# Moving the decoding convolution and the first difference on VectorE's instruction stream

## The diff under test

`decode_conv` is split. The product with the taps runs in VectorE's stream after `spread_done(0)`, the sum and the bias after `spread_done(1)`; the first partial sums of the layer norm move from item 1 to item 2. The product is now written in place over `glu_s`, so it waits until the stores of `out_conf` have ended. ScalarE's first `outer_products` no longer waits for the convolution. `difference(0)` moves from just ahead of the loop over the items to just behind the copies of `chd` and `htok`, ahead of `scale_x(0)`.

```diff
             def outer_products(i):
                 act.wait_ge(b_loaded[i // 2 % 2], 16 * (i // 4 + 1))
-                if i == 0:
-                    act.wait_ge(conv_s_done, 1)
...
             def decode_conv():
                 dve.wait_ge(glu_ready, KD)
-                prod_s = scratch[:, 6200:6200 + KD * KC * NSM]
+                dve.wait_ge(out_conf, 32)
+                prod_s = scratch[:, 14336:14336 + KD * KC * NSM]
                 link(v.tensor_tensor(prod_s.rearrange("p (a b) -> p a b", b=NSM),
                                      glu_s.rearrange("p j k b -> p (j k) b"),
                                      cw.unsqueeze(2).to_broadcast([P, KD * KC, NSM]), ALU.mult))
+
+            def decode_conv_sum():
+
+                prod_s = scratch[:, 14336:14336 + KD * KC * NSM]
                 link(v.tensor_reduce(cat[:, 0:KD, NPR:T], ...
                 v.tensor_tensor(cat[:, 0:KD, NPR:T], cat[:, 0:KD, NPR:T], ...
...
             decode_conv_x()
-            decode_conv()
 
             dve.wait_ge(htok_psum, 1)
...
+            difference(0)
             scale_x(0)
             scale_x(1)
...
-            difference(0)
             for i in range(2 * NG):
...
+                if i == 0:
+                    decode_conv()
                 if i == 1:
+                    decode_conv_sum()
+                if i == 2:
                     dve.wait_ge(proj_evac, POS["c", 5, 0] + 1)
                     dve.wait_ge(conv_s_done, 1)
                     link(v.tensor_tensor(ln_part, cat[:, 0:3, :], cat[:, 3:6, :], ALU.add))
```

More of the change, by code:

```diff
@@ L1551, in scale_x, with difference @@
                 ins.then_inc(xtok_ready, 1)
+            def difference(i):
+                c, gr = divmod(i, NG)
+                dve.wait_ge(acs_loaded[i % NACS], NACS_BASE[i % NACS] + 16 * (i // NACS + 1))
+                if i >= 2:
+                    dve.wait_ge(y_psum, i - 1)
+                for r in range(4):
+                    hd = 4 * gr + r
+                    ins = v.tensor_scalar(mexp[:, i % 2, r, :], acs[i % NACS][:, r, :],
+                                          htok[:, 4 + c, hd:hd + 1], 0.0, ALU.add, ALU.min)
+                ins.then_inc(dif_ready, 1)
+            difference(0)
             scale_x(0)
@@ L1590, in take @@
                 ins.then_inc(y_ready, 1)
[L1592 to L1602, removed]
             def decode(i):
```

## The computation

```python
cconv, new_cbuf = causal_dwconv(glu, cbuf, conf_dw_w, conf_dw_b)
a_out = jax.nn.silu(layernorm(cconv, conf_ln_g, conf_ln_b))
...
at = jnp.moveaxis(d * a_neg.reshape(G, R), 2, -1)
acs = jnp.cumsum(at, axis=-1)
lmat = jnp.exp(segsum(at))
xdt = x * d[..., None]
cb = jnp.einsum('bclgn,bcsgn->bcgls', cc, bb)
y_diag = jnp.einsum('bcgls,bcgrls,bcsgrp->bclgrp', cb, lmat, xdt)
```

## The kernel as it stood

| what | before |
|---|---|
| time, median of 3 runs (range) | 547.87 us (547.24 to 548.41) |
| profiled execution: its time / its span | 549.05 us / 547.3 us |
| TensorE (PE) busy | 516.4 us, 94% |
| VectorE (DVE) busy | 238.8 us, 44% |
| ScalarE (ACT) busy | 163.6 us, 30% |
| GpSimd (POOL) busy | 86.4 us, 16% |
| mean granted TensorE clock | 0.992 |
| data moved by DMA | 162.06 MB, mean 296 GB/s |

### Its profile

How to read it: one execution, slowest core, us unless ns; L and a number is a source line. 1 busy time by engine, 2 the same in 40 slices (tenths; PEclk the granted TensorE clock), 3 DMA queues, 4 the chain that set the end, 5 groups by cost and what they waited for, 6 DMA issues and landing times.

```text
span 547.3 us, 7196 instructions
## 1 busy us (share of the span) xinstructions
PE 516.4 (94%) x2667; PEld 336.6 (61%) x2667; DVE 238.8 (44%) x696; ACT 163.6 (30%) x384; POOL 86.4 (16%) x106
## 2 busy tenths in 40 slices
PE   4999999999899899989899899999999999979993
PEld 3788888886676688878764335353443535335882
DVE  1799897663766964522442003031121303013643
ACT  3211311014348789522422111020201010104433
POOL 5001061802414334530000100000000000000000
PEclk9999999999899999999999999999999999999997
DMA  8933334497896989799648999999999999998002
GB/s 335 296 138 135 146 147 150 137 266 232 229 303 202 355 277 416 260 410 422 261 154 300 400 414 418 418 416 423 413 422 418 417 417 422 418 414 364 2 1 79
DMA packets 37714, 162.06 MB, mean 296 GB/s; under 512 B 6557, under 2 KB 13533, under 8 KB 23472
## 3 DMA queue, kind: packets, MB, share of 16 engines
q1 hardware_dynamic: 27216, 140.28, 66.6%
q0 software_dynamic: 5920, 18.96, 9.7%
q10 hardware_dynamic: 4544, 2.37, 1.7%
HBM read 155.06 MB, written 8.84 MB: 299 GB/s over the span
## 4 chain that ended last, share of the span: by engine, by line
PE 71%; SPq 12%; DVE 5%; DMA 4%; ACT 2%; issue 2%; POOL 2%; DVEq 0%; POOLq 0%; ACTq 0%
PE ps L1053 23%; SPq L452 12%; PE ps L1317 11%; PE ps L1157 10%; PE ps L1348 6%; PE ps L1393 5%; DMA ea<-in_w_moe 4%; PE ps L1297 3%; PE ps L1220 1%; PE ps L1262 1%; PE ps L1020 1%; POOL ring L588 1%; PE ps L1255 1%; DVE cat L1477 1%; PE ps L1044 1%
## 5 line engine op out<-in xcount | busy, mean ns | idle before, releaser
L1053 PE MATMUL ps<-u,ring 128*128 128x264 f32 x640 | 143.9, 386 | 0.0
L1053 PEld LDWEIGHTS ps<-u,ring 128*128 128x128 f32 x640 | 121.4, 190 | 21.5 <-issue 0.8
L1317 PE MATMUL ps<-ring,xraw 128*64 128x512 f32 x328 | 82.7, 593 | 1.0 <-DMA ring<-in_w_moe 1.0
L1847 DVE TENSOR_TENSOR xraw<-xraw,ps 128x512 f32<-128x512 f32 x8 | 5.5, 687 | 152.1 <-PE ps L1317 152.1
L1157 PE MATMUL ps<-cat,ring 128*128 128x264 f32 x256 | 58.0, 387 | 1.5 <-DVE cat L1691 1.5
L1317 PEld LDWEIGHTS ps<-ring,xraw 128*64 128x64 f32 x328 | 27.5, 137 | 46.7 <-issue 42.6
L1157 PEld LDWEIGHTS ps<-cat,ring 128*128 128x128 f32 x256 | 48.4, 190 | 10.6 <-DVE cat L1691 1.9
L1348 PE MATMUL ps<-ring,xraw 128*64 128x512 f32 x176 | 50.0, 596 | 0.7 <-ACT xraw L963 0.7
L689 POOL DMA_INDIRECT xbc<-u_rows,slot_tok x8 | 8.0, 1000 | 215.8 <-DVE slot_tok L1844 215.8
L611 POOL TENSOR_TENSOR glu<-asg 128x256 f32<-128x256 f32 x8 | 21.4, 2669 | 95.2 <-ACT asg L762 95.2
L1839 DVE TENSOR_TENSOR h<-h,ps 128x264 f32<-128x264 f32 x64 | 27.2, 428 | 11.7 <-PE ps L1297 11.1
(11 more groups left out here) (333 smaller groups left out, 687.3 us busy)
## 6 DMA issues: line engine op xcount, KB each, us to landing
ring<-in_w_moe SPq DMA_DIRECT2D x63, 1024.0 KB, 19.8
ring<-in_w_in SPq DMA_DIRECT2D x20, 1024.0 KB, 5.5
ring<-in_w_out SPq DMA_DIRECT2D x8, 1024.0 KB, 8.1
cat<-in_w_moe SPq DMA_DIRECT2D x5, 1024.0 KB, 24.5
u<-in_w_moe SPq DMA_DIRECT2D x5, 1024.0 KB, 19.3
xbc<-in_w_moe SPq DMA_DIRECT2D x5, 1024.0 KB, 21.5
hs<-in_w_moe SPq DMA_DIRECT2D x6, 768.0 KB, 19.1
ring<-in_state_s POOLq DMA_DIRECT2D x8, 512.0 KB, 10.5
```

Source lines behind the costliest of these rows:

```text
L1053: ins = mm(ps[:, BANK[n], 0:T], wv[:, k, q * P:(q + 1) * P], u[:, k, :], start=(k == 0), stop=(k == KD - 1))
L1317: ins = mm(ps[e * CAP:(e + 1) * CAP, gu, :], xg[:, 4 * hf + k, e * CAP:(e + 1) * CAP], quarter(j, k), start=(hf == 0 and k == 0), stop=(hf ...
```

## Timing with the edit

New time over old: 1.0081, so slower.

The changed kernel is slower: 552.73 us, the median of 20 runs, against 547.69 us for the kernel before (20 runs). The ratio is 1.0081, with a 95% interval of 1.006 to 1.0101. Its times lie between 547.02 and 555.07 us, those of before between 546.10 and 553.29 us, where all but one are under 549.5 us.

The account below looks back on a forecast made before the run. TensorE was taken to wait for VectorE between 132 and 149 us; the scaling, now behind the first difference's broadcast, delays the chunk products: 547.87 + 2.6 = 550.5 us. Predicted 550.4 us, range 548.3 to 551.8 us.

Parts of the forecast that it names:

- VectorE's convolution stood in front of the copies: VectorE, decays' copies: moving the convolution's three operations away frees the copies and removes TensorE's 1.50 us idle before line 1115.
- The broadcast, issued at 132.7 us: First broadcast of the decays' sums: lands about 142.3 us, so scaling starts about 143.2 us, chunk products about 144.5.
- The moved convolution costs nothing between the scan items: VectorE's later gaps, 1.9 us before item 0's take and some 5 us before item 1's: convolution fits, no cost.
- The rival: Broadcast lands by 138 us with less traffic; chunk products about 1.6 us earlier, 546.3 us; faster by over 0.2%: 0.12.
- Everything behind is 2.6 us later: After the chunk products: second chunk mask, PE convolution and item 0 follow in order; no slack takes 2.6 us back.
- the term for the delay: TensorE's chunk products: start at about 144.5 us instead of 141.95, 2.6 us later.
- the sum has no term for TensorE's clock: Whole kernel: the forecast's sum was 547.87 + 2.6 = 550.5 us.

## Looking back

### Why the prediction was right in its cause and too small in its size

The main cause of the measured outcome is the place of the first difference: in VectorE's stream it now stands ahead of the scaling of x, and it waits for a broadcast of the decays' sums that lands at about 142.5 us, while the scaling itself could begin at about 138 us (with the difference in its old place it began at 138.35). Shown by two kernels: with the convolution moved alone and the difference in its old place the time was 546.20 us, ratio 0.9978 to before (interval 0.9962 to 0.9994); with the difference moved alone and the convolution in its old place it was 552.98 us, ratio 1.008 (1.0059 to 1.0101), the same as the whole change with 552.73 us and 1.0081. So the change has two halves of opposite sign, and the one hides what the other gives.

- *VectorE's convolution stood in front of the copies, and TensorE waited 1.50 us for it.* Right: with the convolution out of the way that wait is gone, and with the difference in its old place the chunk products begin at 140.40 us instead of 141.95.
- *The broadcast, issued at 132.7 us, lands at about 142.3 us and the change does not move it; the scaling begins at about 143.2 us and the chunk products at about 144.5.* Right: the first difference ran at 142.57 us after 9.71 us of idle time, the scaling at 143.36, the chunk products at 144.69.
- *The moved convolution costs nothing between the scan items.* Right: behind its sum VectorE still waited 0.84 us for TensorE, and alone it made the kernel faster.
- *The rival: the broadcast lands by 138 us and the time is 546.3 us.* It landed after 9.6 us, as before. The time named for the rival is near the 546.20 us of the convolution moved alone, where nothing in front of the scaling waits for the broadcast. That they agree within 0.1 us is in part luck: the chunk products also became 1.52 us shorter there at the higher clock (3.47 to 1.95), and item 0 waited 1.17 us that the rival does not count.
- *Everything behind is 2.6 us later, so the time is 547.87 + 2.6 us; 550.4 us are named, 551.8 at most.* Here the prediction failed: the term for the delay was right (2.74 us in the traces), but the sum has no term for TensorE's clock; it takes the clock for unchanged, and it is not. In the profiled executions the clock added 0.67 us up to item 0 and 1.41 us at the routing stage: 2.74 + 0.67 + 1.41, less some 0.4 us given back at the end, are the 4.4 us between the spans.

How the clock fell is seen in the rows. Before, TensorE was busy for only 1.15 of the 2 us up to 142 us, and the granted clock then lay at 0.58 and 0.56 until 146 us. With the change it stood still for 4.23 us ahead of the chunk products, and the clock lay at 0.50 until 148 us and at 0.62 until 150 us: the level of 1.2 GHz instead of 2.4. The chunk products took 3.78 us. With 18 extra products put into that wait, the granted clock of the profiled execution stayed at 1.00, the chunk products took 1.95 us, and from their begin to item 0 it was 5.48 us instead of 7.84. The Trainium skill's page "TensorE: Matmul & The Clock Gate" (Part 1: The HAM clock gate) states that the clock has these two levels, that the lower one is the default and that activity releases it. The traces agree on the two levels: the same chunk products took 3.78 us beside a granted clock of 0.50 and 1.95 us at 1.00.

The kernel before had paid part of that price too (its chunk products took 3.47 us), so the change added only 0.67 us up to item 0 (3.41 us late there, against 2.74 at the chunk products). The larger part came at the routing stage, 130 us further on: there TensorE waits 1.58 us for ScalarE in either kernel, but in the profiled execution of the changed kernel the granted clock then was 0.59 from 276 to 280 us, against 1.00 before, and the delay grew from 3.42 to 4.83 us. It did so in a second profile of the changed kernel (0.71) and in that of the difference moved alone (0.71, then 0.50), and in none of the other three profiles. Of the 20 runs of the changed kernel seven had a mean granted clock of 0.990 to 0.993, with a median of 549.66 us, and thirteen 0.982 to 0.986, with a median of 553.80 us. The forecast of 550.4 us is near the first group, but where the clock fell in those seven runs is not recorded. Why the second stretch comes with the late kernels is open: the waits of TensorE ahead of it are the same, and no kernel was made to shift that stage alone.

How much of the missed 2.3 us of the median is the clock is not settled either. The kernel with the extra products took 550.57 us, close to the forecast, and the changed kernel beside it 552.62, but the intervals of their ratios to before (1.0032 to 1.0075 and 1.0038 to 1.01) overlap. Nor does the closeness prove the sum: in the profiled execution with the extra products item 0 begins 0.92 us later than in that of before, and the span is 0.5 us longer, while the medians differ by 2.73 us. The kernel before varies too: of 27 runs six had a mean clock of 0.998 and took 546.59 to 547.61 us, and ten had 0.989 or 0.990 and took 547.69 to 549.35 us. One profiled execution of each kernel does not stand for its median.

The broadcast's 9.6 us are probably traffic: from 134 to 142 us the DMA share of before is 0.96 to 1.10, with stores of the convolution's rows, loads for TensorE and three more broadcasts of the same size, issued within 1.8 us behind the first, beside it. Of the three such broadcasts issued between 149 and 167 us one lands after 3.9 us, the others after 10.0 and 11.5. That the traffic is the reason was not tested by itself. The Trainium skill's page "DMA: Bandwidth & Descriptors" (Issuing engines are not separate DMA queues) states that transfers of all issuing engines run on the same 16 DMA engines and interleave. The trace agrees as far as it shows: three queues moved packets in that stretch, and each took about a third of the engines' time.

### What to carry to other kernels

VectorE took its operations in the order of its stream here: the scaling, which could begin at about 138 us, stood behind the difference's wait until 143.36 us. So before an operation is moved up, look up when its latest input lands, here 9.6 us after the issue, and whose inputs the operations behind it feed. When a change moves two things, time each by itself: here one was worth 0.2% and the other cost 0.8%. A TensorE that is made to wait can lose its clock as well, so a delay on its path can cost more than its own length: here a delay of 2.74 us at the chunk products had become 4.83 us behind the routing stage.

### What the runs showed of the hardware

An operation of VectorE with two inputs in SBUF can be held up by one of GpSimd. The bias addition of the convolution, 128x64, took 1.93 us from 138.28 us on in the kernel before, beside a product of GpSimd from 138.18 to 140.11 us; in its new place, with GpSimd idle, it took 0.22 us. GpSimd's row of before:

```profile
138.18 1.93 POOL L600 TENSOR_TENSOR ring<-ea,fold 128x1024 f32<-128x1024 f32 x1
```

The price turned up at another place: the last of the layer norm's partial sums, now one item later, ran beside GpSimd's addition of states. First VectorE's rows of after, then GpSimd's:

```profile
166.64 0.43 DVE L1650 TENSOR_TENSOR ring<-ring 128x264 f32<-128x264 f32 x1
167.11 2.47 DVE L1651 TENSOR_TENSOR ring<-ring 128x264 f32<-128x264 f32 x1
```

```profile
166.63 2.65 POOL L588 TENSOR_TENSOR ring<-ring 128x1024 f32<-128x1024 f32 x1 [11.54 <-ACT ring L824]
```

The two sums have the same size; one took 0.43 us and the other 2.47, ending 0.3 us behind GpSimd. The first began with GpSimd's addition and was not held up; the addition took 2.65 us in its turn, against 2.35 in the kernel before, where VectorE stands idle beside it. VectorE waited for TensorE afterwards (1.19 us), so it cost no time here. The Trainium skill's page "SBUF — State Buffer" (SBUF: two separate sides) states that VectorE and GpSimd share a pair of ports, and that an operation of VectorE with two SBUF inputs, against one of GpSimd that reads SBUF, or that of GpSimd, whichever starts first, takes it for its whole length. The traces agree: 1.93 us against 0.22, and 2.47 against 0.43.
